# Rope projections: half of the rotated part moves from GpSimd to DVE

## What was changed

In the units with rope, DVE makes the second half of the rotated part, right behind its multiply by the cosine table and ahead of the reduction of the next tile. GpSimd makes the first half alone, and the factor of the norm as before. The semaphore `q_u` still counts two for each tile.

```diff
@@ prep_dve, if rope and tt >= 1:
                 e.tensor_tensor(out=heads4(P.tc), in0=heads4(P.t[p % 2]), in1=bc(P.TC[:, p].unsqueeze(2), [128, 2, 8, 64]),
                                 op=ALU.mult).then_inc(c.q_tc, 1)
+                if p >= 2:
+                    e.wait_ge(c.q_rb, T - 2)
+                e.tensor_tensor(out=heads4(P.u[p % 2])[:, :, :, 32:64], in0=heads4(P.t[p % 2])[:, :, :, 0:32],
+                                in1=bc(P.TS[:, p, :, 32:64].unsqueeze(2), [128, 2, 8, 32]), op=ALU.mult).then_inc(c.q_u, 1)
         if tt < NT:
             e.wait_ge(c.q_sq, T + 1)
             e.tensor_reduce(out=P.ss[tt % 3], in_=P.sq[tt % 2].rearrange("p (g d) -> p g d", d=64), axis=AX.X,
@@ prep_pool, if rope and tt >= 1:
             e.tensor_tensor(out=u4[:, :, :, 0:32], in0=t4[:, :, :, 32:64], in1=bc(ts[:, :, :, 0:32], [128, 2, 8, 32]),
-                            op=ALU.mult).then_inc(c.q_u, 1)
-            e.tensor_tensor(out=u4[:, :, :, 32:64], in0=t4[:, :, :, 0:32], in1=bc(ts[:, :, :, 32:64], [128, 2, 8, 32]),
                             op=ALU.mult).then_inc(c.q_u, 1)
```

## The computation

```python
def _rope(x, cos, sin):
    half = x.shape[-1] // 2
    x1, x2 = x[..., :half], x[..., half:]
    return jnp.concatenate([x1 * cos - x2 * sin, x2 * cos + x1 * sin], axis=-1)

# in _diff_branch, u = RMSNorm(x) . W_in, head size d = 64, L = 2048
q, k, v, g = jnp.split(u, 4, axis=-1)
q = _rope(_rmsnorm(q, qk_norm_w[0]), cos, sin) * (d ** -0.5)
k = _rope(_rmsnorm(k, qk_norm_w[1]), cos, sin)
```

## The kernel as it stood

| | before |
|---|---|
| timed runs, median (lowest to highest) | 2773.04 us (2697.99 to 2812.98) |
| profiled execution, time | 2696.22 us |
| profiled execution, span of the slowest core | 2694.7 us |
| busy: PE, PE weight loads | 78%, 41% |
| busy: DVE, ACT, POOL | 49%, 55%, 36% |
| chain that ended last: PE, DVE, POOL, issue | 51%, 12%, 10%, 10% |
| of it the power L598 and the multiply L588 | 4%, 3% |

### One profiled run, no edit

One profiled execution on the slowest core, in us unless ns is written; L12 is line 12 of the kernel. 1 busy time (PEld: TensorE's weight loads), 2 busy tenths in 40 slices (PEclk: granted clock), 3 DMA queues, 4 the chain that ended last, 5 costly groups with the idle time before them and its releaser, 6 DMA issues.

```text
span 2694.7 us, 49364 instructions; the slowest of 8 cores (2668.7 to 2694.7 us)
## 1 busy us (share of the span) xinstructions
PE 2104.8 (78%) x16252; PEld 1112.5 (41%) x16252; DVE 1328.3 (49%) x1874; ACT 1491.1 (55%) x2038; POOL 964.3 (36%) x844
## 2 busy tenths in 40 slices
PE   2786999797886993369848879998968879823898
PEld 1333666454443461024423346664534435500343
DVE  3353454565774001478824534545657730024885
ACT  5235999464654432457623369993655634324563
POOL 3584010343111003568816730013521110044774
PEclk9998999896888996569979989998978889955899
DMA  7104000004232348767650030000043223497785
GB/s 192 27 1 63 12 10 12 9 1 97 95 113 63 40 95 232 260 218 233 205 121 9 1 65 12 10 10 8 5 107 113 97 55 57 105 256 244 229 262 160
DMA packets 181705, 262.95 MB, mean 98 GB/s; under 512 B 43458, under 2 KB 122306, under 8 KB 179412
## 3 DMA queue, kind: packets, MB, share of 16 engines
q1 hardware_dynamic: 130932, 227.14, 26.3%
q0 software_dynamic: 50528, 32.64, 9.1%
HBM read 216.09 MB, written 76.28 MB: 109 GB/s over the span
## 4 chain that ended last, share of the span: by engine, by line
PE 51%; DVE 12%; POOL 10%; issue 10%; DMA 9%; ACT 6%; POOLq 2%; DVEq 1%; SPq 0%; ACTq 0%
PE psall L679 10%; PE psall L501 8%; PE psall L1252 6%; PE psall L666 6%; DMA arena<-xs_d 5%; POOL arena L598 4%; PE psall L1583 4%; PE psall L837 4%; PE psall L1280 3%; POOL arena L588 3%; DVE arena L937 2%; DVE arena L1702 2%; POOLq L386 2%; PE psall L821 2%; POOL arena L1433 2%
## 5 line engine op out<-in xcount | busy, mean ns | idle before, releaser
L501 PE MATMUL psall<-arena 128*128 128x512 bf16 x2048 | 464.0, 386 | 103.7 <-SPq L386 37.4
L712 ACT ACTIVATE arena<-psall 128x1024 bf16<-128x1024 f32 x512 | 476.3, 1051 | 15.3 <-PE psall L666 14.6
L501 PEld LDWEIGHTS psall<-arena 128*128 128x128 bf16 x2048 | 199.7, 99 | 346.1 <-issue 125.4
L679 PE MATMUL psall<-arena 128*128 128x129 bf16 x4096 | 333.3, 223 | 9.3 <-DVE arena L739 4.7
L679 PEld LDWEIGHTS psall<-arena 128*128 128x128 bf16 x4096 | 236.2, 98 | 136.1 <-issue 131.5
L1583 PE MATMUL psall<-arena 128*128 128x512 bf16 x1024 | 244.7, 384 | 25.2 <-DVE arena L1670 22.4
L910 ACT ACTIVATE arena<-psall 128x640 f32<-128x640 f32 (+1 forms) x256 | 173.3, 679 | 137.1 <-DVE arena L937 93.3
L937 DVE TENSOR_TENSOR arena<-arena 128x640 bf16<-128x640 f32 (+1 forms) x256 | 221.5, 897 | 41.8 <-ACT arena L910 40.9
L598 POOL TENSOR_TENSOR arena<-arena 128x16 f32<-128x16 f32 x64 | 221.0, 3453 | 9.5
L527 ACT ACTIVATE arena<-psall 128x1024 f32<-128x1024 f32 x64 | 65.5, 1024 | 262.3 <-PE psall L501 262.2
L666 PE MATMUL psall<-arena 64*128 64x512 bf16 x1024 | 202.1, 388 | 6.8 <-ACT arena L712 3.7
(11 more groups left out here) (197 smaller groups left out, 3539.1 us busy)
## 6 DMA issues: line engine op xcount, KB each, us to landing
arena<-xs_d SPq DMA_DIRECT2D x92, 512.0 KB, 5.9
arena<-x SPq DMA_DIRECT2D x48, 512.0 KB, 5.7
arena<-na_tab SPq DMA_DIRECT2D x16, 1344.0 KB, 6.5
arena<-w_in POOLq DMA_DIRECT2D x20, 1024.0 KB, 20.4
sz_d<-arena SPq DMA_DIRECT2D x64, 256.0 KB, 2.1
xs_d<-arena SPq DMA_DIRECT2D x64, 256.0 KB, 2.3
s_d<-arena SPq DMA_DIRECT2D x64, 256.0 KB, 3.8
arena<-s_d SPq DMA_DIRECT2D x64, 256.0 KB, 5.2
```

Of the source, the lines that this page charges most:

```text
L501: t = e.matmul(out, c.hdnT[:, k, tt * 128:(tt + 1) * 128], c.W8[:, k, j * 512:(j + 1) * 512], start=(k == 0), stop=(k == 7))
L679: t = e.matmul(c.bank(4 + bk)[:, off:off + 129], D.Pt[i % 3][:, a * 128:(a + 1) * 128], D.V[:, kt, h, :], start=(kt == 0 and off == 0), st ...
L712: e.activation(out=D.Pt[i % 3], in_=c.psall[:, (i % 2) * 1024:(i % 2 + 1) * 1024], func=AF.Exp).then_inc(c.a_P, 1)
```

## On the chip

Run time stayed within half a per cent, up by 0.46%.

The kernel got slightly slower: the ratio to the kernel before is 1.0046 (95% interval 1.0024 to 1.0067), about 12 us of 2,699. The profiled execution went from 2696.22 to 2706.60 us, the lowest timed run from 2697.99 to 2705.28 us. The medians over ten runs each, 2773.39 us before and 2710.64 after, can't be set against each other, because six of the ten runs of before were disturbed (cores at a lower granted clock) and none of after; every ratio and comparison here is of undisturbed runs.

A forecast was written before the change was run, and what follows sets the result against it. The prediction took a GpSimd-DVE loop of 9.16 us per rope tile as the bound. Thirty periods, each 0.6 us shorter, give 18 us, with last tiles' 0.7 together 19: from 2,696 to 2,677 us, range 2,660 to 2,765.

The forecast's parts named there:

- What bounds the stage: Rope projections: a loop between GpSimd and DVE with a period of 9.16 us; TensorE, needing 7.07 + 0.61 us, follows.
- GpSimd's second multiply leaves the loop: Rope tiles: the multiply for the second rotated half, about 1.3 us, is taken out of GpSimd's queue.
- DVE's all-SBUF instructions: Rope tiles: an all-SBUF tensor_tensor of DVE seems to hold GpSimd off; GpSimd's multiply 2.26 us beside one, 1.25 without.
- The step that failed: Rope tiles: GpSimd's multiply held through DVE's new 0.65 us multiply too, growing from 2.26 to about 2.9 us.
- The sum: Rope projections: each period 0.6 us less, about 8.55 us; thirty periods give 18 us, with the last tiles 19.
- the last tile of each of the two units: End of each rope unit: the last tile saves another 0.7 us.
- nothing behind them absorbed it: Behind the rope stage: nothing absorbs the forecast 19 us, as the chain runs on through TensorE.
- The risk: Rope tiles: DVE and GpSimd slow each other, new multiply 1.6 us, period 0.3 us longer, 2,706 us; slower had 0.03.
- The range: Whole kernel: 2,660 us, supposing twice the saving, to 2,765, for earlier timed runs spreading from 2,698 to 2,813 us.

## Review

### Why the prediction was wrong

The main cause of the outcome: DVE's new multiply took 1.75 us instead of about 0.65, because GpSimd's multiply was already waiting for its turn, got it when DVE's cosine multiply ended, and kept DVE's next instruction out for 1.06 us. The reduction behind it, which the next norm factor waits for, ended 1.68 us later in the tile, where 0.65 had been forecast. The reduction had about 1.15 us to spare before (it let GpSimd's multiply-add start at about 161.07, and GpSimd's second multiply kept it until 162.22); the other 0.53 us lengthened each tile, to 9.70 us instead of 9.16. With GpSimd's multiply left out the same DVE instruction took 0.69 us and the tile's period fell from 9.70 to 8.63 us.

- What bounds the stage: right. The prediction saw a loop of GpSimd and DVE with a period of 9.16 us in the rope projections, and TensorE following. In every run the period followed that loop, also where TensorE's matmuls were slow (8.75 us for a batch that takes 7.07).
- That GpSimd's second multiply leaves the loop: right. With the second half made by nobody the period was 7.97 us, 1.19 less than before; the prediction put that multiply at about 1.3.
- That DVE's all-SBUF instructions (those with every operand in SBUF) and GpSimd's multiply don't overlap: right, and read from the profile of before, where GpSimd's multiply took 2.26 us beside the cosine multiply and an equal one 1.25 beside an idle DVE. The Trainium skill, page "SBUF — State Buffer", section "SBUF: two separate sides", says that a DVE instruction with two SBUF inputs and a GpSimd instruction that reads SBUF share a pair of ports, and that whichever starts first has it for its whole instruction. For the two multiplies the runs agree (0.69 us alone, 1.75 behind GpSimd's multiply). For the power they don't, and there the measurement decides: a DVE multiply of 128x512 with both inputs in SBUF, started 0.50 us into a power of 3.14 us, took its 0.69 us.
- The step that failed: the prediction expected GpSimd's multiply to be held through DVE's new multiply as well as through the cosine multiply, growing from 2.26 to about 2.9 us, while DVE's took its 0.65 us. It was the other way round. GpSimd's multiply still took 2.25 us, and DVE's was held. The prediction counted the exclusion in one direction alone, as if DVE had first call for all its instructions. But GpSimd's multiply had been waiting since 0.1 us into DVE's cosine multiply, and the new multiply came after it. With DVE's two multiplies exchanged, the new one took 0.69 and the cosine multiply 2.29 us instead of 1.23: in both orders the second one paid.
- The sum: forecast 0.6 us less in each period, measured 0.54 more. For 30 periods that is 16 us, less 0.7 for the last tile of each of the two units (where the add now starts 3.06 us behind the cosine multiply instead of 3.72; this term the prediction had right): 15 us, within the interval of the measured ratio (1.0024 to 1.0067, 6 to 18 us). In the profiled pair the two rope units lost 6.6 and 7.3 us (from the first power of the unit to the first matmul of the next projection), so that nothing behind them absorbed it, as predicted. The whole execution lost 10.4: the stages without the change gave 3.5 back on balance. They differ by more than that both ways in the stretches that begin with the loads of `xs_d` from HBM (3.4 us more in the first layer, 4.3 less in the second), and no run ties this to the change.
- The risk was named (DVE and GpSimd slow each other, the new multiply takes 1.6 us, each period grows by 0.3 us, 2,706 us) and set aside without a row against it. Its mechanism was half right, since only DVE was slowed. That its 2,706 us is the profiled time to the microsecond is luck: the multiply took 1.75 us, the 0.16 us between the end of the reduction and the multiply-add were left out, so the period grew by 0.54, and the other stages gave 3.5 us back. The rows of before had the price of the other order: 1.25 us of GpSimd's work and then the DVE multiply's own 0.65, less an overlap of 0.1 us in the records, make 1.8 us. Which engine goes first they didn't show, because there DVE's cosine multiply was followed by the reduction, which isn't held.
- The range, 2,660 to 2,765 us, holds the measured time because it was drawn far up for the spread of the timed runs of before; that says nothing for the mechanism.
- The clock: in the first rope unit the granted clock of TensorE was 0.94 instead of 0.96 of full speed. Four of its 16 batches of matmuls took about 8.7 us instead of 7.07, because part of each ran at the lower of the two levels (1.2 GHz instead of 2.4; a granted clock of 0.65 from 153.1 to 158.0 us, in the batch of 8.75 us); ahead of each of the four TensorE had been idle for 2.18 or 2.19 us (ahead of fast ones too), in the kernel before for 1.65. It cost nothing: even 8.75 us and the 0.61 of the transposes stay under the period of 9.70.

The move itself wasn't wrong, only its place. With the multiply behind the reduction, which reads one operand and ran beside GpSimd's work unslowed (1.21 us), the kernel took 0.9926 of the time of before (0.9908 to 0.9944), some 20 us less. That this is close to the 19 us that had been forecast for the other order is chance.

### What to carry to other kernels

Before moving an elementwise operation from GpSimd to VectorE, look in the timeline for what the two do at the same moment: two all-SBUF tensor_tensors of DVE in a row, with a multiply of GpSimd waiting, ran here as DVE, GpSimd, DVE, and the second DVE instruction paid for GpSimd's. Put between them an instruction that isn't held beside GpSimd's, here the reduction, which reads a single operand. Such waits show as busy time: compare an instruction's duration with an equal one beside an idle neighbour.

### What the runs showed of the hardware that was not expected

- The turn passes to the engine that waits, at the end of one instruction. In the rope units two DVE multiplies never ran in a row while GpSimd's multiply waited: in the changed kernel all 32 of DVE's new multiplies took 1.74 to 1.77 us, and with the two exchanged all 32 cosine multiplies took 2.28 to 2.30 (GpSimd's took 2.25 us behind a DVE instruction of 1.23, and 1.79 behind one of 0.69).
- Even tiny GpSimd instructions are held: a multiply-add of 16 elements took 1.03 us beside a DVE add of 1,024 elements and 0.20 beside none; the power took 2.89 us free and 3.94 when it started right behind the add.
- Whether the multiply-add or the power catches DVE's add made no difference to the end: 0.21 and 3.72 us before, 1.03 and 2.89 after. With DVE's multiply behind the reduction both were held, 0.50 and 3.94 us, 0.5 us more.
- A power is held by DVE but doesn't hold DVE for its whole time. In the projection of the neighbourhood attention of the kernel before, a DVE multiply with both inputs in SBUF (L1129) ran inside a power and took no longer than the 0.69 us of an equal one alone:

```profile
552.74 0.68 DVE L1126 SCALAR_TENSOR_TENSOR arena<-arena 128x512 f32<-128x512 f32 x1
553.03 3.14 POOL L598 TENSOR_TENSOR arena<-arena 128x16 f32<-128x16 f32 x1
553.53 0.69 DVE L1129 TENSOR_TENSOR arena<-arena 128x512 f32<-128x512 f32 x1
```

So a neighbour's busy time isn't the price: GpSimd's multiply, 1.25 us on 512 elements a partition, cost DVE 1.06 us, and here a power of 2.9 us on 16 elements cost it nothing that shows.
